# Expert weight loads: down loads of the next pair ahead of the gate loads of the pair two ahead

### What does this kernel compute?

```python
for e in range(N_EXPERTS):                              # 16 experts, float32
    act = jax.nn.silu(hf @ w_gate[e]) * (hf @ w_up[e])  # gate, up: 1024 x 512
    out = out + combine[:, e:e + 1] * (act @ w_down[e]) # down: 512 x 1024
```

### What does the change do?

In each step of the loop the two down loads of the next pair are now issued first, then the gate and up loads of expert 0 and of expert 1 of the pair two ahead. Before, the gate and up loads of expert 0 came first and the down loads second. The steps ahead of the loop and the last two loads stay.

```diff
                 with sp.Fori(1, PAIRS // 2 - 1) as two_pairs:
                     for odd in range(2):
-                        step(two_pairs * 2 + odd, odd, (gates_0, downs, gates_1))
+                        step(two_pairs * 2 + odd, odd, (downs, gates_0, gates_1))
                 load_some(r * PAIRS + PAIRS - 1, PAIRS - 1, 1, downs)
```

### What does the profiler show before the change?

How to read it: one execution, slowest core, us unless ns; L and a number is a source line. 1 busy time by engine, 2 the same in 40 slices (tenths; PEclk the granted TensorE clock), 3 DMA queues, 4 the chain that set the end, 5 groups by cost and what they waited for, 6 DMA issues and landing times.

```text
span 724.1 us, 10218 instructions
## 1 busy us (share of the span) xinstructions
PE 696.9 (96%) x4002; PEld 481.0 (66%) x4002; DVE 397.3 (55%) x722; ACT 328.4 (45%) x540; POOL 2.6 (0%) x5
## 2 busy tenths in 40 slices
PE   5999999999999999999999999998999999999894
PEld 3999989767777776799977776874344343343342
DVE  5654744776856978644665668656233323322325
ACT  6553434655758466344457776432123213213214
POOL 1000000000000000000000000000000000000000
PEclk9999999999999999999999999999999999999999
DMA  8974666753645549775344435769999999999961
GB/s 355 421 294 168 229 250 250 283 230 125 233 141 208 183 178 355 301 269 226 117 140 170 155 117 207 302 262 426 420 431 417 428 429 425 423 426 430 417 269 58
DMA packets 20011, 202.18 MB, mean 279 GB/s; under 512 B 2434, under 2 KB 3458, under 8 KB 7428
## 3 DMA queue, kind: packets, MB, share of 16 engines
q1 hardware_dynamic: 19248, 200.61, 69.5%
q10 hardware_dynamic: 724, 1.05, 0.4%
HBM read 200.59 MB, written 1.05 MB: 278 GB/s over the span
## 4 chain that ended last, share of the span: by engine, by line
PE 53%; DMA 3%; DVE 2%; ACT 2%; issue 1%; ACTq 0%; DVEq 0%
PE psum L1241 13%; PE psum L1289 7%; PE psum L886 7%; PE psum L887 7%; PE psum L888 7%; DMA ring<-in_expert_w_down 3%; PE psum L1204 3%; PE psum L1184 2%; PE psum L1125 1%; PE psum L992 1%; DVE ring_rounded L1822 1%; PE psum L1140 1%; PE psum L1266 0%; ACT ring_rounded L1478 0%; PE psum L1122 0%
## 5 line engine op out<-in xcount | busy, mean ns | idle before, releaser
L1822 DVE TENSOR_TENSOR ring_rounded<-ring,ring_rounded 128x1024 fp32r<-128x1024 f32 (+1 forms) x131 | 153.6, 1213 | 60.7 <-ACT ring_rounded L1478 60.7
L1478 ACT ACTIVATE ring_rounded<-ring 128x1024 fp32r<-128x1024 f32 (+1 forms) x132 | 129.6, 1038 | 8.9 <-PE psum L888 8.8
L886 PE MATMUL psum<-hT_rounded,ring_rounded 128*128 128x256 f32 x360 | 102.8, 286 | 0.0
L887 PE MATMUL psum<-work_rounded,ring_rounded 128*128 128x256 f32 x360 | 101.8, 283 | 0.0
L888 PE MATMUL psum<-hT_rounded,ring_rounded 128*128 128x256 f32 x360 | 101.8, 283 | 0.0
L887 PE MATMUL psum<-ring_rounded,hT_rounded 128*128 128x512 f32 (+1 forms) x224 | 86.5, 386 | 0.0
L1241 PE MATMUL psum<-ring,work 128*64 128x512 f32 x320 | 83.8, 592 | 1.2 <-issue 1.2
L886 PE MATMUL psum<-ring_rounded,hT_rounded 128*128 128x512 f32 (+1 forms) x208 | 83.2, 400 | 0.0
L888 PE MATMUL psum<-ring_rounded,work_rounded 128*128 128x512 f32 (+1 forms) x208 | 79.8, 384 | 0.0
L886 PEld LDWEIGHTS psum<-hT_rounded,ring_rounded 128*128 128x128 f32 x360 | 69.0, 192 | 3.0 <-issue 2.5
L887 PEld LDWEIGHTS psum<-work_rounded,ring_rounded 128*128 128x128 f32 x360 | 69.0, 192 | 0.1
(11 more groups left out here) (296 smaller groups left out, 1056.5 us busy)
## 6 DMA issues: line engine op xcount, KB each, us to landing
ring<-in_chunks SPq DMA_DIRECT2D x44, 2048.0 KB, 8.4
ring<-in_expert_w_down SPq DMA_DIRECT2D x16, 2048.0 KB, 16.7
ring<-in_expert_w_gate SPq DMA_DIRECT2D x12, 2048.0 KB, 16.4
ring<-in_expert_w_up SPq DMA_DIRECT2D x8, 2048.0 KB, 19.3
gates<-in_expert_w_up SPq DMA_DIRECT2D x8, 1024.0 KB, 22.2
hT<-in_expert_w_gate SPq DMA_DIRECT2D x4, 1024.0 KB, 16.9
mixed<-in_expert_w_gate SPq DMA_DIRECT2D x4, 1024.0 KB, 19.9
ring<-in_chunks SPq DMA_DIRECT2D x4, 512.0 KB, 7.5
```

The lines of the kernel that those rows point to most:

```text
L886: nc.tensor.matmul(out, a[0], b[0], start=start, stop=False, skip_group_check=True)
L887: nc.tensor.matmul(out, a[0], b[1], start=False, stop=False, skip_group_check=True)
L1478: nc.scalar.activation(as_rounded(high_piece(c, q)), src[:, piece_of(c, q)], ACT.Copy).then_inc(chunk_hi, 1)
L1822: v.tensor_tensor(as_rounded(w[:, piece]), w[:, piece], was_rounded(high_piece(c, q)), ALU.subtract)\
```

### How long did it take before?

| | |
|---|---|
| median of 3 runs | 726.05 us (725.84 to 726.62) |
| profiled execution, its own time | 725.89 us |
| its span in the profile | 724.1 us |
| granted TensorE clock, mean | 0.998 |
| TensorE busy | 696.9 us (96%) |
| bytes read, whole span | 200.59 MB |
| TensorE waiting for down loads (L1289) | 3.2 us in 2 waits, the longest 1.9 us |
| loads into the ring from 470 us on, issue to landing | 8.0 us least, 17.1 median, 30.7 most |

### What was predicted before the run?

TensorE was taken to bound the expert stage nearly everywhere, the load queue a close second. A 4 us hole less 1.1 us slack gave 2.9 us slower, the saved 3.2 us being swallowed: 728.8 us, range 726.2 to 730.8.

### Faster or slower?

The edit cost 0.61% of the run time.

| | before | after |
|---|---|---|
| median of 5 runs each | 726.26 us (725.84 to 726.62) | 730.16 us (729.78 to 732.07) |
| ratio, 95% interval | | 1.0061 (1.0051 to 1.0072) |
| profiled execution, its own time | 725.89 us | 731.88 us |
| its span in the profile | 724.1 us | 730.0 us |
| TensorE waiting for down loads (L1289) | 3.2 us | none |

The change makes the kernel 0.5 to 0.7% slower.

A forecast was written before the change was run, and what follows sets the result against it.

The forecast's parts named there:

- The load queue is a second limit close to TensorE: Expert stage: queue moves 426 GB/s, a pair's six loads take 29.6 us against TensorE's 26.0, falling behind 3.6 a pair.
- The reorder makes a hole at the first step of the loop: First steady step: queue empty at about 570 us stands until pair 2's down products at 573.1, then the first load starts.
- The rival: Follow-up runs' other theory: the order itself costs, each gate load landing two loads later and TensorE waiting; no chance given.
- The hole is 4 us: Empty load queue at the first steady step, estimated at 3 to 6 us, 4 likeliest, never made up afterwards.
- the queue would be through at about 570 us: Before the first steady step: by byte count, loads up to the downs of pair 2 finish at about 570 us.
- 1.1 us of slack: Last pair's second gate/up block: its loads land at 689.7 us, it began at 690.82; this reduces the hole's cost.
- the waits for the down loads go without a gain: Pair 6's down products: 3.2 us of TensorE waits vanish, but lie ahead of the last block's wait and are swallowed.
- The 1.1 us that the new order should win at the end: Forecast's other side: with no hole the order alone counts and gains up to 1.1 us, for 725.0 us.

### Why was the prediction right, and where it was short?

The prediction was 728.8 us, slower, and 730.16 us was measured, against 726.26 before. The main cause is the one it named. SyncE issues its loads in program order, and at the first step of its load loop the changed order puts two down loads in front. They wait for the down products of the pair of experts that TensorE is at (pair 2 of 0 to 7), and by the time these are done every load issued earlier has landed. So the load queue stands empty for 5.0 us of its work (2.14 MB fewer moved from 560 to 615 us, at 429 GB/s), and in a stage that is limited by that queue to within about a microsecond this is not made up. With no load moved, and SyncE only made to wait there for the same product, the kernel lost 5.2 us.

Point by point:

- *The load queue is a second limit close to TensorE.* Right. With several loads in it, it moves 426 GB/s, before and after. The Trainium skill, page "DMA: Bandwidth & Descriptors", section "Bandwidth", gives 425 GB/s for one 16 MB transfer into the on-chip memory, though issued from another engine; the rate here is as high.
- *The reorder makes a hole at the first step of the loop.* Right, and shown. With no load moved and only SyncE's wait put ahead of that step, the kernel lost 5.2 us; with that step alone in the new order 4.6 us; with the new order in the last two steps alone, where the queue has work left, 0.05% (interval -0.05 to +0.15%). The rival, that the loss comes from gate loads landing two loads later, falls with that.
- *The hole is 4 us.* Short by 1: it was 5.0. The 4 was chosen inside a range of 3 to 6 and is no sum: 3.1 us of empty queue and the 3.1 us by which the quickest load outlasted its transfer would have made 6.2. That the queue would be through at about 570 us held (the rate falls from 569.5 us on). In half-microsecond slices at 426 GB/s, about 3.3 us went until the first load was issued at 573.74 us, and about 1.7 us on its start: it landed 8.2 us after its issue, 3.3 more than its 4.93 us of transfer, and until the second one was released 3.4 us later it ran alone without filling the engines. The Trainium skill, page "DMA: Bandwidth & Descriptors", section "Rules for kernel authors", advises to issue a load early so that its fixed cost overlaps with compute. Here TensorE did compute meanwhile, but the queue, which is the limit, had no other load to move.
- *The last gate/up block (the gate and up products of the last pair's second expert) has 1.1 us of slack, the rest is lost, and the waits for the down loads go without a gain.* Right. In the profile the waits of 3.2 us at the down products are gone, and 6.6 us of waits at gate/up blocks have come. The last block starts 3.8 us later, after the stage's own later start is taken off: 5.0 less 1.1 is 3.9.
- *Left out: the clock.* In the profiled execution TensorE's granted clock fell to 0.50 at the end of a 2.6 us wait in front of the last block, and the block took 8.54 instead of 7.02 us, on top of the 3.8. The Trainium skill, page "TensorE: Matmul & The Clock Gate", section "Part 1: The HAM clock gate", says that the array's clock is at 1.2 GHz after idleness and at 2.4 GHz after activity; the rows agree as to these two levels and to a fall behind a wait. The length of a wait alone does not tell: the two waits of 1.9 and 1.2 us before the change left the clock at 1.00, and so did one of 2.4 us after it, while one of 2.0 us was followed by a fall with the first step alone in the new order. How much of this is in the median of 730.16 us is open, since the five runs lie at 729.8 to 732.1 us and only the one at 731.88 has a profile. So that the median's loss of 3.9 us equals 5.0 less 1.1 may be luck.

Holes of all kernels side by side, from bytes missing between 560 and 615 us in the profiled execution, against time lost to the kernel before in the same comparison:

| what was changed | hole, us | lost, us (medians) | by the ratio's interval, us |
|---|---|---|---|
| new order in the last two steps alone | 0 | 0.8 | -0.4 to 1.1 |
| new order in all steps but the first | 2.4 | 2.7 | 1.5 to 3.6 |
| new order in all four steps (the change) | 5.0 | 3.9 | 3.7 to 5.2 |
| new order in the first step alone | 4.9 | 4.6 | 3.0 to 5.4 |
| old order, SyncE waits for the first down product of pair 2 | 5.3 | 5.2 | 3.5 to 6.0 |
| old order, SyncE waits for the second | 8.8 | 9.0 | 7.7 to 10.2 |

The loss follows the hole, whatever the order, to about a microsecond. Finer than that the runs do not go. The 1.1 us that the new order should win at the end shows in the profiles of the change and of the run with the last two steps changed (the last block 1.0 us earlier), but not in the times, whose intervals overlap. With all steps but the first changed it should have left 2.4 less 1.1, so 1.3 us of loss; the last block started 1.9 us later there, and why is open.

### What carries over to other kernels?

When loads share one queue that is issued in program order, put first what is released first: a load that waits for the end of a block keeps everything behind it from starting, and the price is the time from the moment the queue runs dry to that release, and the slow start after it. Work out how much is still queued at that point for the first step of a loop as well as for its steady state: here the first of the four steps had no backlog, and the second ran dry for 2.4 us once the first no longer did. In this stage, within about a microsecond of its transfer limit, an empty queue of 5.0 us cost 3.9 to 4.6, though the changed kernel's first wait on TensorE came 90 us after it.

### What did the runs show of the hardware?

- Gathering small waits into one longer one can cost more than it saves: two waits of 1.9 and 1.2 us (granted clock 1.00 throughout) became one of 2.3 us ahead of the last gate/up block, which then started 1.0 us earlier but ran 8.79 instead of 7.02 us, with the clock at 0.50 for part of it.
- A fall of the clock cost little where TensorE had to wait for a later load anyway: with the old order and the hole alone, pair 6's down products took 8.78 us instead of twice 3.6, but half of them had to wait for a load until 685.8 us anyway, and about 0.2 us were lost to the clock; in front of the last gate/up block after the change, with all its loads landed, it cost 1.5 us.
- A 2,048 KB load on an empty queue took 8.2 us from issue to landing, and while it was alone the rate stood at 33 to 360 GB/s for 2.0 us after its first half microsecond; with loads queued behind each other one takes 4.93 us.
